# Joining six edits: wide attention scores, scaled key latents, more weight buffers, token-major conv inputs

## The edit

Window: the order of the 130 columns becomes neighbour, own 64, partner's 64, neighbour, so that the 128 tokens without the two neighbours ("edges") are contiguous. A head's scores are one matmul of 128 rows; the two edge rows of four heads are gathered into one tile every fourth head. The normalization of the key latents is applied to the latents (`ckn`), and no longer to each head's keys and to the values; the copies of the keys go from VectorE to ScalarE. Values lie in four groups of four heads. The copies that broadcast the decay rows are issued from SyncE's queue, between weight loads, in place of GpSimd. The gate and input of the short convolution are computed with tokens as rows and turned back by transposes. Homes become 50, and scratch for descriptors shrinks to 512.

```diff
-ONCE = [("mla_out", 0), ("mla_out", 1)]
-NB_EARLY, NB_SPLIT, NB_LATENT, NB_SCORED, NB_ATTENDED, NB_OUT, NB_V, NB_ROWS = 12, 10, 7, 4, 3, 2, 1, 1
-AT_LATENT = 13 + len(ONCE) + NB_EARLY + NB_SPLIT
+ONCE = [("mla_out", n) for n in range(6)]
+NB_FREE, NB_EARLY, NB_SPLIT, NB_LATENT, NB_SCORED, NB_ATTENDED, NB_OUT, NB_V, NB_ROWS = 4, 12, 10, 8, 4, 2, 2, 1, 1
+AT_LATENT = 13 + len(ONCE) + NB_FREE + NB_EARLY + NB_SPLIT
 AT_SCORED = AT_LATENT + NB_LATENT + 8
 AT_ATTENDED = AT_SCORED + NB_SCORED
-AT_OUT = AT_ATTENDED + NB_ATTENDED + 6
+AT_OUT = AT_ATTENDED + NB_ATTENDED + 8 - len(ONCE)
...
     @block.sync
...
+            if j >= len(EARLY) + 5 and (j - len(EARLY)) % 2 and j < len(EARLY) + 33:
+                spread_decays((j - len(EARLY) - 1) // 2)
-        w.wait_ge(*whole("ssm_out_b", 7))
         for j, (name, n) in enumerate(later_units):
-            if j == NB_EARLY:
+            if j == NB_FREE:
+                w.wait_ge(*whole("ssm_out_b", 7))
+            if j == NB_FREE + NB_EARLY:
                 w.wait_ge(*whole("kv_down", 3))
...
+            for g in range(3):
+                if j == AT_SCORED if g == 2 else before_unit[j] == later["qa", g + 2]:
+                    w.wait_ge(s_val, 2 * g + 2)
+                    once(ONCE[3 + g])
             if j == AT_SCORED:
-                w.wait_ge(s_max, 32)
+                w.wait_ge(s_max, 20)
...
         def scores(h):
-            for i in range(2):
-                o = opened(("sc", h, i))
-                e.matmul(o[0:HW2, :], q[:, HW2 * i:HW2 * i + HW2], kh[:, :], start=True, stop=True).then_inc(s_sc, 1)
+            o = opened(("sc", h))
+            e.matmul(o[:, :], queries(h)[:, MAIN], KH[h % 4][:, :], start=True, stop=True).then_inc(s_sc, 1)
+
+        def edge_scores(g):
+            for i in range(4):
+                m = e.matmul(o[32 * i:32 * i + 4, :], queries(4 * g + i)[:, 0:W:EDGE], KH[i][:, :], start=True, stop=True)
+            m.then_inc(s_sc, 1)
...
-            for j in range(KT):
-                for p in range(2):
-                    window_tile(("cx", j, p), "mix_cx", 2 * j + p, XW)
+            oc, ox, oe = opened("gc"), opened("xb"), opened("ce")
+            for k in range(KT):
+                edges, at = XW[:, k, 0:T + 2:T + 1], (k == 0, k == KT - 1)
+                for i, o in enumerate((oc, ox)):
+                    u = fetch("mix_cx", 2 * k + i)
+                    for p in range(2):
+                        e.matmul(o[64 * p:64 * p + 64, :], own(k), u[:, 512 * p:512 * p + 512], start=at[0], stop=at[1])
+                for i in range(2):
+                    u = WB[slot[later["mix_cx", 2 * k + i]]]
+                    for p in range(2):
+                        m = e.matmul(oe[64 * i + 32 * p:64 * i + 32 * p + 2, :], edges, u[:, 512 * p:512 * p + 512],
+                                     start=at[0], stop=at[1])
+                    m.then_inc(s_used, 1)
...
@@ vector: latents, project, attention
+                    for t in range(2):
+                        e.tensor_tensor(CK[:, t, :], CK[:, t, :], PB[bk.bank["spread ck"]][:, :], ALU.mult).then_inc(s_ckn, 1)
...
-                        e.tensor_tensor(KH[h % 4][0:64, :], o[64 * p:64 * p + 64, :], RK[64 * p:64 * p + 64, :],
-                                        ALU.mult).then_inc(s_kh, 1)
...
-                    for i in range(2):
-                        w.wait_ge(s_sc, 2 * h + i + 1)
-                        m = e.tensor_tensor_reduce(out=PP[h % 3][0:HW2, S * i:S * i + S],
+                    e.tensor_tensor_reduce(out=pp, in0=PB[bk.bank["sc", h]][:, :], in1=MK[:, 0:S], scale=1.0, scalar=BIG,
+                                           op0=ALU.add, op1=ALU.max, accum_out=sm[:, 0:1]).then_inc(s_max, 1)
```

More of the change, by code:

```diff
@@ L126, in slot_plan @@
 def slot_plan(units):
-    free = [(i, None) for i in range(NB_EARLY + NB_SPLIT)]
+    free = [(i, None) for i in range(NB_FREE + NB_EARLY + NB_SPLIT)]
     more = {AT_LATENT: NB_LATENT, AT_SCORED: NB_SCORED, AT_ATTENDED: NB_ATTENDED, AT_OUT: NB_OUT, AT_V: NB_V,
@@ L145, in slot_plan, with window_tokens @@
     return slots, last
+def window_tokens(core):
+    own, other = T * core, T * (core ^ 1)
+    return [max(own - 1, 0), *range(own, own + T), *range(other, other + T), min(own + T, S - 1)]
 def window_parts(core):
-    own, other = T * core, T * (core ^ 1)
-    tokens = [max(own - 1, 0), *range(own, own + T), min(own + T, S - 1), *range(other, other + T)]
+    tokens = window_tokens(core)
     parts = []
@@ L387, in low @@
         return sb(name, shape, dt, stack, "left")
+    unused = [low(f"free{i}", [128, 1024], F32, top) for i in range(NB_FREE)]
     ph = ExitStack()
@@ L450, in build_in @@
     MK = low("MK", [128, 2 * S], F32, ph)
-    ROWG = low("ROWG", [128, 3 * 512], F32, ph)
-    WS = low("WS", [128, A_HEADS * T], F32, ph)
+    gains = low("gains", [128, 3 * 512 + A_HEADS * T], F32, ph)
+    ROWG, WS = gains[:, 0:3 * 512], gains[:, 3 * 512:]
     small = low("small", [128, 12 * W], F32, ph)
     CQR = low("CQR", [128, 3, W], F32, ph)
-    st3 = [low(f"st3{i}", [128, 4, 2], F32, ph) for i in range(3)]
+    st3 = [low(f"st3{i}", [128, 4], F32, ph) for i in range(3)]
+    ste = [low(f"ste{i}", [128, 4], F32, ph) for i in range(2)]
     vs, vr, RTK, SSV, SVV, R2 = [low(n, [128, 4], F32, ph) for n in ("vs", "vr", "RTK", "SSV", "SVV", "R2")]
@@ L458, in build_in @@
     ph.close()
-    WB = [x[:, :] for x in (*WB, *slots, *raw)]
+    WB = [x[:, :] for x in (*unused, *WB, *slots, *raw)]
     def cut(x, *sizes):
@@ L474, in build_in @@
     craw, CK = [craw0, craw1], tiles(ck, 2)
-    WB += cut(hf_, 1024, 1024) + cut(rows[:, :], 1024, 1024) + cut(KV[:, 7 * S:], 1024, 1024, 1024)
+    WB += cut(hf_, 1024, 1024) + cut(rows[:, :], 1024, 1024) + cut(KV[:, 7 * S:], 1024, 1024, 1024) + [xlf[:, 3072:]]
     TBW, RSW, TQW, TAW, RQW, SVW, SSW, *QT = cut(small[:, :], *[W] * 12)
-    VT = tiles(xrf, 4)
-    *PP, PT1, cq = cut(xlf, 2 * S, 2 * S, 2 * S, 4 * W, 3 * W)
+    vt = cut(xrf, *[1024] * 4)
+    VT = [tiles(x, 4) for x in vt]
+    VT2 = xrf.rearrange("p (g k c) -> p g k c", g=4, k=4)
+    *PP, pt0, cq = cut(xlf, S, S, S, 8 * W, 3 * W)
+    PE = [RK, RS[:, :]]
     CQ = tiles(cq, 3)
-    og, sqc, PT0 = cut(hf_[:, 2048:], KT * W, 3 * W, 4 * W)
-    OG, SQC, PT = tiles(og, KT), cut(sqc, W, W, W), [PT0, PT1]
+    sqc, pt1 = cut(hf_[:, 2048:], 3 * W, 8 * W)
+    SQC, PT = cut(sqc, W, W, W), [pt0, pt1]
     hid, *gu = cut(xrf, FT * W, W, W, W, W)
@@ L538, in build_in @@
     s_flip, s_nct = sem("s_flip"), sem("s_nct")
-    s_cumout, s_db = sem("s_cumout"), [sem(f"s_db{i}") for i in range(2)]
+    s_cumout, s_db = sem("s_cumout"), sem("s_db")
     s_u, s_conv, s_silu = sem("s_u"), sem("s_conv"), sem("s_silu")
@@ L686, in build_in, with of_head, of_edges, turned_no @@
     pieces = head_steps()
+    def of_head(h):
+        return h + 1 + (h + 2) // 4
+    def of_edges(g):
+        return 5 * g + 3
+    def turned_no(h):
+        return h + 1 + 2 * ((h + 2) // 4)
     def place_project(h):
@@ L699, in build_in @@
         if h >= 2:
-            for b in range(2):
-                bk.place(("pt", h - 2, b), 4 + b, (s_turn, 2 * (h - 2) + b + 1), (s_pt, 2 * (h - 2) + b + 1))
+            bk.place(("pt", h - 2), 4 + h % 2, (s_turn, of_head(h - 2)), (s_pt, turned_no(h - 2)))
         if h < 16:
-            for i in range(2):
-                bk.place(("sc", h, i), i, (s_sc, 2 * h + i + 1), (s_max, 2 * h + i + 1))
+            if h % 4 == 3:
+                bk.place(("et", h // 4), ring.next(), (s_turn, of_edges(h // 4)), (s_pt, 6 * (h // 4) + 4))
+            bk.place(("sc", h), h % 2, (s_sc, of_head(h)), (s_max, of_head(h)))
+            if h % 4 == 1:
+                bk.place(("es", h // 4), ring.next(), (s_sc, of_edges(h // 4)), (s_max, of_edges(h // 4)))
             place_project(h)
@@ L762, in _, with spread_decays, once @@
         w = Waits(e)
+        def spread_decays(q):
+            if q == 2:
+                w.wait_ge(s_cumout, 64)
+                w.wait_ge(s_nct, 1)
+                w.wait_ge(s_chl, 1)
+            for h in (2 * q, 2 * q + 1):
+                if q > 2:
+                    w.wait_ge(s_ll, h - 1)
+                e.dma_start(DB[h % 2][:, :], cum[h:h + 1, :].to_broadcast([128, S])).then_inc(s_db, 16)
+        def once(i):
+            k = later[i]
+            e.dma_start(WB[slot[k]], dr[i[0]][i[1]]).then_inc(s_wb[group[slot[k]]], 16)
         e.dma_start(H[:, 0, :], dr["x"][0]).then_inc(s_x[0], 16)
@@ L804, in _ @@
                 w.wait_ge(*used("mla_in", MLA_ORDER[-1]))
-                for i in ONCE:
-                    j = later[i]
-                    e.dma_start(WB[slot[j]], dr[i[0]][i[1]]).then_inc(s_wb[group[slot[j]]], 16)
+                for i in ONCE[0:3]:
+                    once(i)
         w.wait_ge(s_fin, 1)
@@ L998, in window_tile @@
                     w.wait_ge(ready[0], ready[1] + t + 1)
-                m = e.matmul(o[:, 0:W], u[:, 128 * t:128 * t + 128], x[:, t, :], start=t == 0, stop=t == k - 1)
```

(190 more changed lines are left out.)

209 lines of the change are left out of this document (97 added, 112 removed).

## The computation

```python
# block 1, layer 2 (16 heads; 64 + 32 wide keys, 64 wide values; 256 latents)
ckv, k_rope = split(rms_norm(h, g_kv_in) @ w_dkv)
k_nope, v = split(rms_norm(ckv, g_ckv) @ w_ukv)
p = softmax(mask(q_nope @ k_nope.T + q_rope @ k_rope.T) * scale)      # causal
h = h + ((p @ v) * silu(gate)) @ w_out
# block 2
x = x + 0.5 * swiglu(rmsnorm(x, ffn1_norm))
z = rmsnorm(x, mix_norm) @ w_in              # 7168 wide: u, v, gate_b, gate_c, xb, g_a, g_b
y_a = spatial_gating(gelu(u), gelu(v)) @ w_proj_a
y_b = (gate_b * short_conv(gate_c * xb, conv_w)) @ w_proj_b      # 3 taps over tokens
x = x + (sigmoid(g_a) * y_a + sigmoid(g_b) * y_b) @ w_out
x = x + 0.5 * swiglu(rmsnorm(x, ffn2_norm))
```

## Baseline

| | |
|---|---|
| time, 3 runs | median 854.31 us (848.98 to 960.76) |
| profiled execution | 853.31 us |
| span of the slowest core (core 7) | 851.6 us |
| spans of cores 0 to 5 | 844.2 to 846.5 us, mean clock 0.987 to 0.993 |
| spans of cores 6 and 7 | 851.4 and 851.6 us, mean clock 0.958 |
| busy, core 7: PE, DVE, ACT, POOL | 826.2, 480.2, 357.9, 41.0 us |
| weight queue (q1) | 158.95 MB |

### One profiled run, no edit

The page is one execution under the profiler, slowest core; times in us unless marked ns, Lnnn a source line. Parts: engine busy times, 40 slices in busy tenths (PEclk is TensorE's granted clock), DMA queues, the critical chain, the costliest instruction groups (busy, mean ns, idle before and its releaser), DMA issues.

```text
span 851.6 us, 12097 instructions; the slowest of 8 cores (844.2 to 851.6 us)
## 1 busy us (share of the span) xinstructions
PE 826.2 (97%) x4679; PEld 600.9 (71%) x4679; DVE 480.2 (56%) x1024; ACT 357.9 (42%) x711; POOL 41.0 (5%) x112
## 2 busy tenths in 40 slices
PE   7999999999999999999999998999999999988996
PEld 6887777777777788888955558999998596322332
DVE  4979999999888664688838872422200242001001
ACT  5476988787887643433145665100011100001000
POOL 1000100300030120000010000000000000000000
PEclk8999999999999999999999999999999988878888
DMA  8351454546464233317999216999999999999992
GB/s 235 98 127 51 107 115 99 127 105 115 99 124 100 75 99 99 96 57 206 322 324 309 75 50 186 319 333 295 291 308 326 294 333 311 333 324 322 325 333 87
DMA packets 48793, 168.95 MB, mean 198 GB/s; under 512 B 5600, under 2 KB 6112, under 8 KB 48736
## 3 DMA queue, kind: packets, MB, share of 16 engines
q1 hardware_dynamic: 45632, 158.95, 59.3%
q0 software_dynamic: 2240, 7.34, 6.5%
q10 hardware_dynamic: 864, 1.90, 0.7%
HBM read 167.83 MB, written 0.33 MB: 197 GB/s over the span
## 4 chain that ended last, share of the span: by engine, by line
PE 84%; DVE 8%; ACT 4%; issue 2%; DMA 1%; SPq 0%; DVEq 0%; ACTq 0%
PE pb L999 14%; PE pb L1007 12%; PE pb L832 11%; PE pb L834 11%; PE pb L833 11%; PE pb L1172 5%; PE pb L943 4%; PE pb L1268 3%; PE pb L1123 2%; PE pb L1058 2%; PE pb L1187 2%; PE pb L1089 2%; PE pb L1078 1%; DMA H<-in_x 1%; DVE CV L1757 1%
## 5 line engine op out<-in xcount | busy, mean ns | idle before, releaser
L832 PE MATMUL pb<-XR,wr 128*128 128x512 f32 x344 | 141.7, 412 | 0.0
L833 PE MATMUL pb<-XL,wr 128*128 128x512 f32 x344 | 135.2, 393 | 0.0
L834 PE MATMUL pb<-XR,wl 128*128 128x512 f32 x344 | 135.0, 392 | 0.0
L1297 ACT ACTIVATE wr<-raw 128x1024 fp32r<-128x1024 f32 (+1 forms) x60 | 62.2, 1037 | 58.6 <-PE pb L834 55.7
L1585 DVE TENSOR_TENSOR wl<-raw,wr 128x1024 fp32r<-128x1024 f32 (+1 forms) x60 | 72.1, 1202 | 25.2 <-ACT wr L1297 25.1
L999 PE MATMUL pb<-XW,wb 128*128 128x130 f32 x640 | 75.9, 279 | 2.4 <-DVE SG L1973 1.6
L832 PEld LDWEIGHTS pb<-XR,wr 128*128 128x128 f32 x344 | 65.1, 189 | 16.8 <-issue 3.6
L999 PEld LDWEIGHTS pb<-XW,wb 128*128 128x128 f32 x640 | 74.4, 194 | 3.1 <-DVE SG L1973 2.0
L834 PEld LDWEIGHTS pb<-XR,wl 128*128 128x128 f32 x344 | 65.0, 189 | 14.4
L833 PEld LDWEIGHTS pb<-XL,wr 128*128 128x128 f32 x344 | 65.3, 190 | 12.6 <-issue 0.2
L1757 DVE SCALAR_TENSOR_TENSOR CV<-U,vec,CV 128x512 f32<-128x512 f32 x72 | 54.1, 752 | 2.5
(11 more groups left out here) (395 smaller groups left out, 1315.7 us busy)
## 6 DMA issues: line engine op xcount, KB each, us to landing
raw<-in_ssm_in SPq DMA_DIRECT2D x40, 512.0 KB, 4.1
wb<-in_mix_rows SPq DMA_DIRECT2D x26, 512.0 KB, 6.1
wb<-in_ffn_in SPq DMA_DIRECT2D x24, 512.0 KB, 12.6
wb<-in_ffn_out SPq DMA_DIRECT2D x17, 512.0 KB, 16.7
wb<-in_ffn_a SPq DMA_DIRECT2D x17, 512.0 KB, 13.8
DB<-cum POOLq DMA_DIRECT2D x28, 256.0 KB, 5.6
wb<-in_mla_in SPq DMA_DIRECT2D x11, 512.0 KB, 11.7
raw<-in_ssm_out_a SPq DMA_DIRECT2D x8, 512.0 KB, 4.0
```

The costliest lines, as they stand in the source:

```text
L832: e.matmul(o, r, xr, start=first, stop=False)
L833: e.matmul(o, r, xl, start=False, stop=False)
L834: return e.matmul(o, l, xr, start=False, stop=last)
L1297: e.activation(wr[j % NS][:, 0:width(j)], raw[j % NR][:, 0:width(j)], ACT.Copy).then_inc(s_hi, 1)
```

## Measured

Run time went down by 2.4%.

The changed kernel takes 831.89 us (median of 10 runs, 830.34 to 832.62), the kernel before 853.48 us (median of 10). The ratio is 0.9756 with a 95% interval of 0.9739 to 0.9772: 2.4% or about 21 us faster.

The account below looks back on a forecast made before the run. Weight arrivals bound core 0, TensorE work core 7: core 0 gains 10 (attention, latents) + 14 (weights), ending near 823 us; core 7 gains 10 + 5 (conv inputs), about 836. Predicted 834 us, range 822 to 844.

Parts of the forecast that it names:

- two sums: Whole run: core 0 ends near 823 us; core 7, bound by TensorE, at about 836.
- What bounds where: Behind the attention: weight arrivals end core 0 at full clock; TensorE work ends core 7, at a clock of 0.83.
- Attention, 10 us together with the latents' new order: Attention and latents: scores, softmax idle time and latents' order together save 10 us on every core.
- Scores and edges with their transposes: Attention: 27.5 us of scores become 13.8, plus edges 3.4 to 6.9 and transposes about 2; net gain 5 to 8.
- my lower bound of 0.86: Attention: edge scores add 0.86 to 1.72 us per four heads.
- TensorE's named waits in the stage: Attention: with the softmax in one instruction for two, some 3 us of the stage's idle time go.
- The latents' new order: Latents: their changed order gains about 1 us.
- nine units, 14 us: Weight queue: 61 units loadable when scoring ends instead of 52; nine of 0.52 MB at 325 GB/s save 14 us later.
- Core 7 at 836: Core 7, bound by TensorE at a fallen clock, loses only 10 + 5 of 851.6 us: about 836.
- My 5 us for TensorE's saved work in the conv inputs: Conv inputs, core 7: 33.5 us become twice 8.56 plus 10 to 18 for edge columns and transposes; gain about 5.
- Decay rows and latent scaling, 0: Both changes are off the path and gain 0 us.
- The slower ending: Decay rows in the weight queue delay weights: 15 places, 2 us each, about 866 us; slower by over 2%: 0.04.

## Afterwards

### Why the prediction was right, and which terms of it were mis-sized

The change made the kernel about 21 us faster (medians 853.48 and 831.89 us) where I had forecast 20 (834 us, range 822 to 844). The total held, but it was a value chosen between two sums, about 823 us for cores at full clock and about 836 for cores whose clock falls. The first was too good and the second stood on a fall that did not come, so a part of the agreement is luck.

**Main cause.** Behind the attention the run is bound by the weight queue, which moves 300 to 330 GB/s until about 815 us. On cores at full clock (a mean clock of 0.98 or more), which end at 845.4 us before and 828.3 after, two things moved its end. The attention ends 10.6 us earlier, and the queue, whose homes are full, had no use for the longer one. And four more homes cycle in the feed-forward layer (42 in place of 38), so four units fewer are left when TensorE begins to use weights faster than they come. With these four homes taken away again the kernel took 838.95 us and its cores ended at 834.5, 6.2 us later. 845.4 - 10.6 - 6.2 = 828.6, and 828.3 was measured. The other 4 us of the 21 come from cores whose clock fell: before, 18 of 32 core runs had a mean clock of 0.953 to 0.959, ended at 851.4 us in the median and set the time; after, none of 88 was below 0.970. Why the clock no longer fell is not shown (below).

**What bounds where: right.** I had read two limits, the queue on core 0 and TensorE on core 7. The changed kernel with the conv inputs put back into window tiles shows both at once: with 6 us more of TensorE's work, cores at full clock ended at 825.5 and 828.2 us on weights, while a core at a mean clock of 0.957 beside them ended at 841.6 on matmuls.

**Attention, 10 us together with the latents' new order: right in sum, one term wrong.** Scores and edges with their transposes gave 9.4 - 1.6 = 7.8 us, in the forecast 5 to 8. A group of four edge matmuls took 1.04 us, near my lower bound of 0.86. TensorE's named waits in the stage fell by 2.3, I had said 3. The latents' new order was given 1 us and brought none (value projection at 429.23 and 429.15 us). That the whole gain reaches the end was tested by issuing the score matmuls twice: the attention grew by 12.4 us and the cores ended 12.3 us later.

**Weights, "nine units, 14 us": the step that failed.** I took for less traffic behind the attention all units that can be loaded before it ends. I counted the units that may be loaded when scoring ends, 61 against 52. But the lead is lost again in the feed-forward layer, where a unit takes TensorE 1.79 us (22 units in 39.4 us) and the queue about 1.6 (0.52 MB at 325 GB/s): the queue fills all homes and then waits (0.69 busy in the first 7 us, 0.99 before). What is left of a lead is the number of homes that cycle there, 42 against 38. Four units at 1.6 us are 6.4 us. Two variants of the changed kernel show it, one without the four homes that are free from the start, one with two homes used once in place of six. Both could load 57 units at the end of scoring, but the first has 38 cycling homes and its cores ended at 834.5, the second has 42 and its cores ended at 828.6. So cores at full clock gained 17 us and not 24, and core 0 ended at 829.1, not near 823.

**Core 7 at 836: wrong in its premise, about right in size.** I kept the clock fall at the start of the conv inputs. In the profiled execution of the changed kernel no core fell there: core 7 kept 1.00 through this stage, waited for weights, and ended at 826.6. Cores of the changed kernel with a mean clock of 0.97 ended at 829.1 us in the median, against 828.3 at full clock; where such cores were looked at (three, in the variant with two homes used once) the clock had fallen only behind 730 us, with the tail's waits for weights to absorb it. With the conv inputs back in window tiles the clock fell at their start again, on a core whose stages then lay 10 us ahead of those of core 7 before. This speaks for the row form of these matmuls (tokens as weights, the unit moved 512 columns at a time) as what keeps the clock. Two things speak against taking it as settled. In the changed kernel with window tiles the fall was traced only in an execution in which two other cores were slower still (0.921 and 0.924). And the row form does not exclude a low clock: in one of four executions of the variant with two homes used once, two cores had a mean clock of 0.957 and 0.958, as core 7 before. So the link is likely and not shown. These two cores ended at 835.1 and 835.4 us, so my sum of 836 is about what a core takes whose clock does fall.

My 5 us for TensorE's saved work in the conv inputs were right as work (at full clock 28.8 us became 22.7, and the new transposes take 1.0) and worth nothing on full-clock cores. They were not what my terms gave: 33.5 less twice 8.56 less 10 to 18 is between 6 us gained and 2 lost. The edge columns and transposes cost less than I had allowed: 0.97 us for each of eight pairs of units, 7.8 in all, and the 1.0.

**Decay rows and latent scaling, 0: right as far as seen.** The slower ending that I had allowed for, in which weight loads wait behind the loads of the decay rows in one queue, did not come. TensorE has no wait for weights in front of the attention in either trace, and the value projection starts at the same time, though SyncE, which issues the loads, now waits 26.5 us in 15 places for the scan: as many waits as I feared, but they did not reach TensorE. These parts were not undone one by one.

The Trainium skill, on the page "TensorE: Matmul & The Clock Gate", section "Seeing it yourself", tells of a peak-current limiter that takes a whole die to 13/16 (81.2%) once three of its cores run dense matmuls. The level agrees with the 0.81 of these traces. The reach does not: in the kernel before, cores 4 and 5 stood at 1.00 from 700 to 720 us while cores 6 and 7 of the same die stood at 0.81, and all four ran matmuls without a gap at 1.00 from 660 to 678 us. Here the measurement decides.

### What to carry to other kernels

Where a stage uses weights more slowly than they arrive (here 1.79 us against about 1.6 for a unit), the queue fills every buffer, and all lead gained before is cut to the number of buffers that cycle through the stage. Count buffers at the moment from which use outruns supply, not at the last stall. Ask for each core whether it ends on weights or on matmuls: the same 6 us of matmuls were worth nothing on one core, while the core beside it, at a lower clock, had them on its path.

### What I had not expected of the hardware

The clock of TensorE fell for a pair of cores. Before, cores 6 and 7 went from 1.00 to 0.81 at the start of the conv inputs, when window tiles of 130 columns followed row tiles, while cores 4 and 5 of the same die stayed at 1.00. The granted 0.81 lies between the engine's two levels, 1.2 and 2.4 GHz, which show here as 0.50 and 1.00. The 256 records took 33.48 us on core 7 and 28.76 at full clock on core 0.

Four float32 matmuls of 128 x 4 weights and 512 moving columns, placed at four different groups of 32 output rows, took 1.04 us together, while one of 128 x 65 or 128 x 128 took 0.86: they run almost wholly beside each other. The Trainium skill, on the page "TensorE: Matmul & The Clock Gate", section "Part 3: Packing small matmuls — row/col tiling", says that matmuls given different tiles of the array run in it at the same time; the trace agrees for these four.
